# Axial attention on Trainium2: the value products of two key blocks issued together, after every second head

## The chip, the cores and the metric

One core of one Trainium2 chip runs the whole program. The metric is the device time of one execution in microseconds. The kernel before takes 4145.64 us (median of three runs, 4143.83 to 4145.86 us).

## The reference, cut to what matters

The program is a two-layer encoder applied to a prompt of 512 tokens and a sample of 1024 tokens. The change lies in the attention of the second layer only, where every token sees every token of its own group (the prompt or the sample):

```
q, k, v = split(x @ w_in)                # 16 query heads, 4 key/value heads, 64 wide
q, k = rms_norm and 2-D rotary           # per head
def attend(qi):                          # a block of 128 queries
    s = einsum('bqkgd,bskd->bkgqs', qi, k).astype(float32) * scale
    p = softmax(s, axis=-1)
    return einsum('bkgqs,bskd->bqkgd', p, v)
```

Everything is float32 at the interface.

## The kernel before, in words

The program is written engine by engine with semaphores; each engine runs its instructions in the order in which the code issues them, and nothing else sets the order. The attention stage is the function `axial_attention` (L1517). It goes over twelve tiles of 128 queries: four for the prompt (512 keys, the **short group**) and eight for the sample (1024 keys, the **long group**). A tile has 16 heads in two **sets** of eight (`SET`, `side` 0 and 1), so there are 8 sets in the short group and 16 in the long one.

For one head the work is this:

- TensorE, `qk` (L1582): scores of 128 queries against all keys, into one of two PSUM tiles `s_ps[n % 2]`; two or four matmuls with 512 columns.
- VectorE, `top` (L1627): the negative row maximum, from PSUM.
- ScalarE, `exps` (L1664): exponential and row sum. VectorE, `invert` (L1631): the reciprocal of the sum. ScalarE, `norm` (L1669): the probabilities `p`, scaled.
- TensorE, `turn` (L1590): `p` is transposed into the PSUM tile `t_ps`, one 128x128 block for each 128 keys, four or eight of them. There is one `t_ps`.
- VectorE, `copy` (L1638): `t_ps` goes to SBUF, into `pT`, which has a half for each side.

When all eight heads of a set are transposed, the products with the values follow, `pv` (L1597): for each block `k` of 128 keys two matmuls, one for each of the two value heads of the side, 64 weight columns and 512 moving columns (four heads at once), added up in `o_ps[side]` over the key blocks. They are spread over the heads of the next set. ScalarE's `out` (L1673) takes the result away, once per set.

The eight PSUM banks of the core are all taken: four by the two `s_ps` of 1024 columns, two by `t_ps`, one each by the two `o_ps`.

The order on the three engines, for the step of head `n` of a set, with `AHEAD` = 2:

- TensorE (`run`, L1603): `qk` of head n+2, `turn` of head n, then, if there is a set before this one in its group and n is below the number of key blocks, `pv` of block n of the set before.
- VectorE (`run`, L1640): `top` of head n, `copy` of head n-2, `invert` of head n.
- ScalarE (`run`, L1676): `exps` of head n, `norm` of head n, and `out` at n = 2.

The waits that matter here: `turn` waits for the probabilities of its head and for the copy of the head before it (`pT_ready`), since both use `t_ps`; `qk` of head n+2 waits for the exponentials of head n, which free `s_ps`.

```
pe.wait_ge(p_ready, number(tile, side, n + 1))
pe.wait_ge(pT_ready, number(tile, side, n + 1))
for k in range(nk // P):
    last = nc.tensor.transpose(t_ps[:, k * P:(k + 1) * P], ...)
```

`schedule` (L1534) calls `run` for the sets of a group in turn; the first set of each group has no set before it and so no value products among its heads, and the last set's products come in one piece behind it (L1616).

Of the kernel before, what the change touches and what calls it, by code (L numbers as in the profile page):

```python
# [14 lines left out]
P = 128  # L15
# [1501 lines left out]
def axial_attention(c, m, keys, values, cat):  # L1517
# [5 lines left out]
    with c.stage():  # L1523
# [22 lines left out]
        def set_before(tile, side):  # L1546
            return (tile, 0) if side == 1 else (tile - 1, 1)

        def number(tile, side, n=0):

            return tile * AX_H + (side * SET + n)

        with c.block() as block:

            @block.sync
            def _(sp):
                sp.dma_start(ident[:], m["ident"]).then_inc(loaded, 16)
                with sp.Fori(0, TILES) as t:
                    for side in range(2):

                        sp.wait_ge(scores, number(t, side, SET))
                        sp.dma_start(q[:, side, :].bitcast(F32), m["qT_parts"][bass.ds(t * P, P), side * SET * P:(side + 1) * SET * P]).then_inc(q_in[side], 16)

            @block.tensor
            def _(pe):
                pe.sem_inc(scores, 2 * SET)
                pe.sem_inc(pT_done, NB)
                pe.sem_inc(pv_done, 2)
                pe.wait_ge(loaded, 16)
                for g in range(len(SEQ)):  # L1570
                    nk, first = SEQ[g], GROUP_FIRST[g]

                    def qk(tile, side, n):
                        if n >= SET:
                            tile, side, n = (tile, 1, n - SET) if side == 0 else (tile + 1, 0, n - SET)
                        if n == 0:
                            pe.wait_ge(q_in[side], tile * 16 + 16)
                        pe.wait_ge(expd, number(tile, side, n + 1))
                        for b in range(nk // HALF):
                            at = first * P + b * HALF  # L1580
                            for part in range(2):
                                last = nc.tensor.matmul(s_ps[n % 2][:, b * HALF:(b + 1) * HALF], q[:, side, n * P:(n + 1) * P],  # L1582
                                                        keys[:, 2 * (2 * side + n // SHARE) + part, at:at + HALF], start=(part == 0), stop=(part == 1))
                        last.then_inc(scores, 1)

                    def turn(tile, side, n):
# [3 lines that stand above are left out]
                            last = nc.tensor.transpose(t_ps[:, k * P:(k + 1) * P], p[:, n % NB, k * P:(k + 1) * P], ident[:])  # L1590
                        last.then_inc(pT_done, 1)

                    def pv(tile, side, k):
                        if k == 0:
                            pe.wait_ge(o_out, tile * 2 + side + 1)
                        for kv in range(2):
                            last = nc.tensor.matmul(o_ps[side][DH * kv:DH * (kv + 1), :], values[:, first + k, (2 * side + kv) * DH:(2 * side + kv + 1) * DH],  # L1597
                                                    pT[:, side, k, SHARE * kv:SHARE * (kv + 1), :].rearrange("p h n -> p (h n)"),
                                                    start=(k == 0), stop=(k == nk // P - 1))
                        if k == nk // P - 1:  # L1600
                            last.then_inc(pv_done, 1)

                    def run(tile, side, before, at_last):  # L1603
                        for n in range(SET):
                            if not (at_last and n + AHEAD >= SET):
                                qk(tile, side, n + AHEAD)
                            turn(tile, side, n)
                            if before and n < nk // P:

                                pv(*set_before(tile, side), n)  # L1610

                    for n in range(AHEAD):
                        qk(first, 0, n)
                    schedule(pe, g, run)
                    pe.wait_ge(pT_ready, number(first + GROUP_TILES[g], 0, 1))
                    for k in range(nk // P):  # L1616
                        pv(first + GROUP_TILES[g] - 1, 1, k)

            @block.vector
            def _(v):  # L1620
                v.sem_inc(pT_ready, 1)
                for g in range(len(SEQ)):
                    nk, first = SEQ[g], GROUP_FIRST[g]

                    def top(tile, side, n):
                        v.wait_ge(scores, number(tile, side, n + 1 + 2 * SET))
                        nc.vector.tensor_reduce(col[:, n % NB, 0:1], s_ps[n % 2][:, 0:nk], AX.X, ALU.max, negate=True).then_inc(top_ready, 1)  # L1627

                    def invert(tile, side, n):
                        v.wait_ge(expd, number(tile, side, n + 3))  # L1630
                        nc.vector.reciprocal(col[:, n % NB, 2:3], col[:, n % NB, 1:2]).then_inc(inverse, 1)  # L1631

                    def copy(tile, side, n):
                        v.wait_ge(pT_done, number(tile, side, n + 1 + NB))
                        if n == 0:

                            v.wait_ge(pv_done, tile * 2 + side + 1)
                        nc.vector.tensor_copy(pT[:, side, 0:nk // P, n, :], t_ps[:, 0:nk].rearrange("p (k n) -> p k n", k=nk // P)).then_inc(pT_ready, 1)  # L1638

                    def run(tile, side, before, at_last):  # L1640
                        for n in range(SET):
                            top(tile, side, n)
                            if n >= AHEAD:
                                copy(tile, side, n - AHEAD)
                            elif before:
                                copy(*set_before(tile, side), n - AHEAD + SET)
                            invert(tile, side, n)
                        if at_last:
                            for n in range(SET - AHEAD, SET):
                                copy(tile, side, n)  # L1650

                    schedule(v, g, run)

            @block.scalar
            def _(act):
                act.sem_inc(expd, 2)
                act.sem_inc(o_out, 2)
                for g in range(len(SEQ)):
                    nk, first = SEQ[g], GROUP_FIRST[g]

                    def exps(tile, side, n):
                        act.wait_ge(top_ready, number(tile, side, n + 1))
                        act.wait_ge(pT_done, number(tile, side, n + 1))
                        nc.scalar.activation(p[:, n % NB, 0:nk], s_ps[n % 2][:, 0:nk], ACT.Exp, bias=col[:, n % NB, 0:1],  # L1664
                                             accum_out=col[:, n % NB, 1:2]).then_inc(expd, 1)

                    def norm(tile, side, n):
                        act.wait_ge(inverse, number(tile, side, n + 1))
                        nc.scalar.activation(p[:, n % NB, 0:nk], p[:, n % NB, 0:nk], ACT.Copy, scale=col[:, n % NB, 2:3]).then_inc(p_ready, 1)  # L1669

                    def out(tile, side):
                        act.wait_ge(pv_done, tile * 2 + side + 3)
                        nc.scalar.activation(cat[:, SHARE * side:SHARE * (side + 1), bass.ds(tile * P, P)],  # L1673
                                             o_ps[side][:].rearrange("p (j n) -> p j n", j=SHARE), ACT.Copy).then_inc(o_out, 1)

                    def run(tile, side, before, at_last):  # L1676
                        for n in range(SET):
                            exps(tile, side, n)
                            norm(tile, side, n)
                            if n == AHEAD and before == 2:  # L1680

                                out(tile - 1, side)

                    schedule(act, g, run)
                    for side in range(2):
                        out(first + GROUP_TILES[g] - 1, side)
# [150 lines left out]
```

## Time and profile before

| | us |
|---|---|
| median of three runs | 4145.64 |
| the profiled execution, its time | 4145.14 |
| the profiled execution, first to last instruction (span) | 4143.4 |
| TensorE matmul busy | 3563.4 (86%) |
| VectorE busy | 2640.1 (64%) |
| ScalarE busy | 2021.5 (49%) |
| mean granted TensorE clock over the span | 0.921 |
| attention stage: transposes (L1590), first to last start | 2308.5 to 2817.8 |

The attention stage takes about an eighth of the span. The page's shares are averages over stages of quite different kinds, so the stage has to be read by itself, in the timeline and in the list of waits cut to its time.

### The profile page before, as it was taken

Reading aid. Unit: us, or ns where it says so; the run is one execution under the profiler, and the core shown is the slowest. Engines: PE = TensorE matmul, PEld = TensorE weight load, DVE = VectorE, ACT = ScalarE, POOL = GpSimd, SP = SyncE. Lnnn points to the kernel's source line nnn. Section 1 sums busy time; section 2 is a strip of 40 time slices with the busy share of each in tenths; the row PEclk is TensorE's granted clock in tenths of the full one; section 3 lists DMA queues with packets and bytes.
Section 4 is the critical chain, followed back from the end, with each engine's and each line's share of the span. In section 5 each row is a group of like instructions: output and inputs, shape, how many; then the busy total and the mean of one; then the engine's idle time right before and its main releaser. Section 6 shows DMA issues by size and latency. Waiting matters only on the chain. (4 is left out here: it accounts for less than half of the span.)

```text
span 4143.4 us, 55637 instructions
## 1 busy us (share of the span) xinstructions
PE 3563.4 (86%) x19780; PEld 2883.9 (70%) x19780; DVE 2640.1 (64%) x3849; ACT 2021.5 (49%) x2725; POOL 608.0 (15%) x552
## 2 busy tenths in 40 slices
PE   8997675791999999996999689997928999999990
PEld 6885553681999999996454356654828999999980
DVE  1116997457676666774565678884575667666666
ACT  1113554221666666663233678783215666666650
POOL 0003765001011111110111000000001111111103
PEclk9998777895999999998999899998968999999995
DMA  2000000424777777874221100003336777777743
GB/s 106 31 26 27 18 13 1 128 107 133 251 249 243 251 242 246 254 242 129 113 84 66 47 26 20 20 20 94 120 103 221 243 248 254 248 251 242 241 152 139
DMA packets 359326, 585.25 MB, mean 141 GB/s; under 512 B 17217, under 2 KB 283457, under 8 KB 357697
## 3 DMA queue, kind: packets, MB, share of 16 engines
q1 hardware_dynamic: 331072, 480.23, 34.5%
q0 software_dynamic: 14336, 50.34, 5.5%
q10 hardware_dynamic: 13824, 53.48, 3.2%
q8 instruction: 54, 0.88, 0.1%
q14 instruction: 40, 0.32, 0.0%
HBM read 505.36 MB, written 78.64 MB: 141 GB/s over the span
## 5 line engine op out<-in xcount | busy, mean ns | idle before, releaser
L1078 PE MATMUL h_ps<-xT,high 128*128 128x384 f32 x3584 | 1066.6, 360 | 2.7 <-DVE xT L1200 2.7
L1196 DVE TENSOR_TENSOR low<-raw,high 128x2048 fp32r<-128x2048 f32 x384 | 876.9, 2284 | 148.3 <-ACT high L1140 148.3
L1079 PE MATMUL h_ps<-xT,low 128*128 128x192 f32 x3584 | 906.1, 253 | 0.0
L1140 ACT ACTIVATE high<-raw 128x2048 fp32r<-128x2048 f32 x384 | 732.9, 1909 | 283.5 <-PE yp_ps L1111 176.5
L1079 PEld LDWEIGHTS h_ps<-xT,low 128*128 128x128 f32 x3584 | 685.2, 191 | 1.3
L1078 PEld LDWEIGHTS h_ps<-xT,high 128*128 128x128 f32 x3584 | 675.9, 189 | 5.0 <-issue 3.5
L1245 DVE TENSOR_TENSOR gate_up<-h_ps,cross 128x384 f32<-128x384 f32 x256 | 142.7, 558 | 309.3 <-ACT cross L1159 309.3
L406 POOL TENSOR_TENSOR conv<-conv,product 128x497 f32<-128x497 f32 (+14 forms) x240 | 245.4, 1059 | 438.0 <-ACT product L574 438.0
L1003 POOL TENSOR_TENSOR still<-still 128x1 f32<-128x1 f32 x96 | 25.6, 267 | 1705.0 <-DVE work L1262 1297.0
L1381 PE MATMUL qkv_ps<-w_in,xT 128*128 128x512 f32 x576 | 255.6, 600 | 8.7 <-ACT xT L1401 6.9
L1159 ACT ACTIVATE cross<-h_ps 128x384 f32<-128x384 f32 x256 | 125.5, 490 | 278.8 <-PE h_ps L1082 278.7
L1627 DVE TENSOR_REDUCE col<-s_ps 128x1 f32<-128x1024 f32 (+1 forms) x192 | 200.4, 1044 | 79.6 <-PE s_ps L1582 79.1
L1664 ACT ACTIVATE p<-s_ps,col 128x1024 f32<-128x1024 f32 (+1 forms) x192 | 186.5, 971 | 59.0 <-DVE col L1627 59.0
L1669 ACT ACTIVATE p<-p,col 128x1024 f32<-128x1024 f32 (+1 forms) x192 | 193.5, 1008 | 44.2 <-DVE col L1631 44.2
L1582 PE MATMUL s_ps<-keys,q 128*128 128x512 f32 x640 | 201.4, 429 | 13.8 <-DMA q<-rows_qT_parts 11.4
L1582 PEld LDWEIGHTS s_ps<-keys,q 128*128 128x128 f32 x640 | 107.2, 191 | 146.0 <-issue 130.2
L1381 PEld LDWEIGHTS qkv_ps<-w_in,xT 128*128 128x128 f32 x576 | 108.5, 192 | 141.7 <-issue 127.2
L1102 PE MATMUL y_ps<-low,hT 128*128 128x512 f32 x512 | 204.1, 399 | 0.0
L1101 PE MATMUL y_ps<-high,hT 128*128 128x512 f32 x512 | 204.0, 398 | 0.0
L1107 PE MATMUL yp_ps<-high,hT 128*128 128x512 f32 x512 | 201.9, 394 | 0.0
L1111 PE MATMUL yp_ps<-low,hT 128*64 128x512 f32 x512 | 201.7, 394 | 0.0
L1638 DVE COPY pT<-t_ps 128x1024 f32<-128x1024 f32 (+1 forms) x192 | 198.9, 1036 | 4.1 <-PE t_ps L1590 4.1
(206 smaller groups left out, 6489.6 us busy)
## 6 DMA issues: line engine op xcount, KB each, us to landing
raw<-moe_w_gate SPq DMA_DIRECT2D x128, 1024.0 KB, 5.2
raw<-moe_w_up SPq DMA_DIRECT2D x128, 1024.0 KB, 7.7
raw<-moe_w_down SPq DMA_DIRECT2D x128, 1024.0 KB, 6.9
rows_x<-x ACTq DMA_DIRECT2D x36, 512.0 KB, 2.6
x<-x SPq DMA_DIRECT2D x24, 512.0 KB, 3.4
rows_acc<-ax ACTq DMA_DIRECT2D x24, 512.0 KB, 2.9
r<-rows_acc SPq DMA_DIRECT2D x24, 512.0 KB, 3.3
rows_qT_parts<-qT ACTq DMA_DIRECT2D x12, 1024.0 KB, 3.9
```

Source lines behind the costliest of these rows:

```text
L406: pool.tensor_tensor(conv[:, i:i + 1, lo:hi], conv[:, i:i + 1, lo:hi], product[:, at % RING:at % RING + 1, lo + step:hi + step], ALU.add). ...
L1078: nc.tensor.matmul(ps, wh[:, n, k, :], xT[:, u, k, :, :].rearrange("p s n -> p (s n)"), start=(k == 0), stop=False)
L1079: nc.tensor.matmul(ps[:, 0:SLOTS], wl[:, n, k, :], xT[:, u, k, 0, :], start=False, stop=False)
L1101: nc.tensor.matmul(y_ps[:, cols], hT[:, f, SC + 2 * PC:2 * SLOTS], wh[:, j, cols], start=False, stop=False)
L1102: nc.tensor.matmul(y_ps[:, cols], hT[:, f, 0:SC], wl[:, j, cols], start=False, stop=end)
L1107: return nc.tensor.matmul(yp_ps[:, cols], hT[:, f, SC:SC + 2 * PC], wh[:, j, cols], start=first, stop=end)
L1111: return nc.tensor.matmul(yp_ps[0:PC, cols], hT[:, f, SC:SLOTS], wl[:, j, cols], start=False, stop=False)
L1140: nc.scalar.activation(split_view(high, at), piece_view(at), ACT.Copy).then_inc(high_ready, 1)
L1196: nc.vector.tensor_tensor(split_view(low, at), piece_view(at), split_view(high, at).bitcast(F32), ALU.subtract).then_inc(low_ready, 1)
L1381: last = nc.tensor.matmul(qkv_ps[:, n * HALF:(n + 1) * HALF], xT[:, k * P:(k + 1) * P], w[:, k, n * HALF:(n + 1) * HALF], start=(k == 0), ...
L1582: last = nc.tensor.matmul(s_ps[n % 2][:, b * HALF:(b + 1) * HALF], q[:, side, n * P:(n + 1) * P], keys[:, 2 * (2 * side + n // SHARE) + pa ...
L1627: nc.vector.tensor_reduce(col[:, n % NB, 0:1], s_ps[n % 2][:, 0:nk], AX.X, ALU.max, negate=True).then_inc(top_ready, 1)
```

## The change

TensorE's order alone is written otherwise: the value products are no longer issued one key block after each head, but two key blocks after each odd head (blocks 0 and 1 after head 1, 2 and 3 after head 3, and so on); after an even head there are none. Each block's matmuls, their operands, the order in which a sum is added up, all buffers and all semaphores stay as they are.

```
                             turn(tile, side, n)
-                            if before and n < nk // P:
-
+                            if before and n % 2 == 1 and n < nk // P:
+
+                                pv(*set_before(tile, side), n - 1)
                                 pv(*set_before(tile, side), n)
```

In the rows below `s_ps` are the scores of a head (`qk`), `t_ps` the transposes (`turn`), `o_ps` the value products (`pv`; x2 is one key block, one matmul for each of two value heads).

TensorE, long group, two heads in the middle of the last set, before and then after the change:

```order
L1582 MATMUL s_ps_261<-keys,q 128x512 x4
L1590 MATMUL t_ps<-ident,p 128x128 x8
L1597 MATMUL o_ps_264<-pT,values 64x512 x2
L1582 MATMUL s_ps_262<-keys,q 128x512 x4
L1590 MATMUL t_ps<-ident,p 128x128 x8
L1597 MATMUL o_ps_264<-pT,values 64x512 x2
```

```order
L1582 MATMUL s_ps_261<-keys,q 128x512 x4
L1590 MATMUL t_ps<-ident,p 128x128 x8
L1582 MATMUL s_ps_262<-keys,q 128x512 x4
L1590 MATMUL t_ps<-ident,p 128x128 x8
L1597 MATMUL o_ps_264<-pT,values 64x512 x4
```

Between the transposes of the even head and those of the odd one only the scores of one head are left; between those of the odd head and the next even one stand both blocks of products and the scores of one head.

TensorE, short group, the first four heads of a set, before and then after:

```order
L1582 MATMUL s_ps_261<-keys,q 128x512 x2
L1590 MATMUL t_ps<-ident,p 128x128 x4
L1597 MATMUL o_ps_264<-pT,values 64x512 x2
L1582 MATMUL s_ps_262<-keys,q 128x512 x2
L1590 MATMUL t_ps<-ident,p 128x128 x4
L1597 MATMUL o_ps_264<-pT,values 64x512 x2
L1582 MATMUL s_ps_261<-keys,q 128x512 x2
L1590 MATMUL t_ps<-ident,p 128x128 x4
L1597 MATMUL o_ps_264<-pT,values 64x512 x2
L1582 MATMUL s_ps_262<-keys,q 128x512 x2
L1590 MATMUL t_ps<-ident,p 128x128 x4
L1597 MATMUL o_ps_264<-pT,values 64x512 x2
```

```order
L1582 MATMUL s_ps_261<-keys,q 128x512 x2
L1590 MATMUL t_ps<-ident,p 128x128 x4
L1582 MATMUL s_ps_262<-keys,q 128x512 x2
L1590 MATMUL t_ps<-ident,p 128x128 x4
L1597 MATMUL o_ps_264<-pT,values 64x512 x4
L1582 MATMUL s_ps_261<-keys,q 128x512 x2
L1590 MATMUL t_ps<-ident,p 128x128 x4
L1582 MATMUL s_ps_262<-keys,q 128x512 x2
L1590 MATMUL t_ps<-ident,p 128x128 x4
L1597 MATMUL o_ps_264<-pT,values 64x512 x4
```

Here there are four key blocks, so the products sit behind heads 0 to 3 before and behind heads 1 and 3 now; heads 4 to 7 have none in either kernel.

VectorE's order is the same in both; a head's step in the short group:

```order
L1627 TENSOR_REDUCE col<-s_ps_261 128x1
L1638 COPY pT<-t_ps 128x4x128
L1631 RECIPROCAL col<-col 128x1
L1627 TENSOR_REDUCE col<-s_ps_262 128x1
L1638 COPY pT<-t_ps 128x4x128
L1631 RECIPROCAL col<-col 128x1
```

A copy of transposes stands behind the row maximum of the head two further on.

## Rows read from the trace of the kernel before

**Rows 1.** The page's head: the span of the profiled execution.

```profile
span 4143.4 us, 55637 instructions
```

**Rows 2.** Busy time by window; length, then PE, PEld, DVE, ACT, POOL, clock, DMA.

```profile
2460.13:2811.94 351.81, 351.81 (x1872) 211.20 (x1873) 294.73 (x352) 281.56 (x366) 0.00 (x0) 1.00 0.06 20
```

**Rows 3.** Waits between 2480 and 2815 us: us in total, times, longest.

```profile
DVE col L1627 <- PE s_ps L1582: 38.4, 111, 0.3
...
PE t_ps L1590 <- DVE pT L1638: 0.7, 1, 0.7
```

**Rows 4.** Timeline, long group with products, TensorE: start us, us, instruction.

```profile
2463.17 1.04 PE L1590 MATMUL t_ps<-ident,p 128*128 128x128 f32 x8
2464.13 1.08 PE L1597 MATMUL o_ps<-pT,values 128*64 128x512 f32 x4
2465.14 1.19 PE L1582 MATMUL s_ps<-keys,q 128*128 128x512 f32 x4
2466.17 1.04 PE L1590 MATMUL t_ps<-ident,p 128*128 128x128 f32 x8
```

**Rows 5.** Timeline of the same stretch, VectorE.

```profile
2463.37 1.22 DVE L1627 TENSOR_REDUCE col<-s_ps 128x1 f32<-128x1024 f32 x1 [0.52 <-PE s_ps L1582]
...
2464.51 1.21 DVE L1638 COPY pT<-t_ps 128x1024 f32<-128x1024 f32 x1
...
2465.86 0.16 DVE L1631 RECIPROCAL col<-col 128x1 f32<-128x1 f32 x1
```

**Rows 6.** Timeline, long group, its first set, which has no products among its heads.

```profile
2447.34 1.06 PE L1590 MATMUL t_ps<-ident,p 128*128 128x128 f32 x8 [0.56 <-DVE pT L1638]
2447.42 1.21 DVE L1627 TENSOR_REDUCE col<-s_ps 128x1 f32<-128x1024 f32 x1
...
2448.16 1.17 PE L1582 MATMUL s_ps<-keys,q 128*128 128x512 f32 x4
...
2448.54 1.21 DVE L1638 COPY pT<-t_ps 128x1024 f32<-128x1024 f32 x1
...
2449.90 1.06 PE L1590 MATMUL t_ps<-ident,p 128*128 128x128 f32 x8 [0.56 <-DVE pT L1638]
```

**Rows 7.** Timeline, weight loads of the last set's products, first and last of fourteen pairs.

```profile
2819.97 0.14 PEld L1597 LDWEIGHTS o_ps<-pT,values 128*64 128x64 f32 x2 [0.28 <-issue]
...
2825.55 0.14 PEld L1597 LDWEIGHTS o_ps<-pT,values 128*64 128x64 f32 x2 [0.29 <-issue]
```

**Rows 8.** Timeline, one set of the short group, TensorE, heads 0, 1, 4 and 5.

```profile
2337.18 0.63 PE L1590 MATMUL t_ps<-ident,p 128*128 128x128 f32 x4 [0.54 <-DVE pT L1638]
2337.74 1.08 PE L1597 MATMUL o_ps<-pT,values 128*64 128x512 f32 x4
2338.75 0.73 PE L1582 MATMUL s_ps<-keys,q 128*128 128x512 f32 x2
2339.32 0.60 PE L1590 MATMUL t_ps<-ident,p 128*128 128x128 f32 x4
...
2339.85 1.08 PE L1597 MATMUL o_ps<-pT,values 128*64 128x512 f32 x4
...
2345.63 0.60 PE L1590 MATMUL t_ps<-ident,p 128*128 128x128 f32 x4
2345.99 0.71 PE L1582 MATMUL s_ps<-keys,q 128*128 128x512 f32 x2
2347.27 0.63 PE L1590 MATMUL t_ps<-ident,p 128*128 128x128 f32 x4 [0.57 <-DVE pT L1638]
```

**Rows 9.** Timeline, ScalarE taking a set's result out of PSUM.

```profile
2608.43 0.58 ACT L1673 ACTIVATE cat<-o_ps 128x512 f32 x1
```

**Rows 10.** Busy time by window, columns as above: two stretches with waits of TensorE.

```profile
2450.00:2460.00 10.00, 7.88 (x48) 5.88 (x48) 9.56 (x12) 9.21 (x12) 0.00 (x0) 1.00 0.15 52
2423.00:2426.00 3.00, 1.16 (x9) 0.75 (x7) 1.91 (x4) 2.50 (x5) 0.00 (x0) 0.88 0.51 175
```

**Rows 11.** Timeline, products of the short group's last set, behind the second of them.

```profile
2427.57 5.88 PE L1597 MATMUL o_ps<-pT,values 128*64 128x512 f32 x16 [0.78 <-DVE pT L1638]
```

## The prediction, made before the change was run

> **What bounds the kernel now.** The change touches TensorE's order in the attention stage alone, so I read that stage. First the span [rows 1], to have the sum's base. Then the busy time by window: in the long group, once products are issued (2460.13 to 2811.94 us), TensorE is busy for 351.81 of 351.81 us, at a granted clock of 1.00 (2.4 GHz), VectorE for 294.73 and ScalarE for 281.56 [rows 2]. That makes 117 heads of 3.007 us, and in the list of waits TensorE waited once for a copy in this stretch, for 0.7 us, while VectorE waited 111 times for scores, 38.4 us in all [rows 3]. So here TensorE's own work sets the time and every wait for it is hidden. The timeline then gives the head's parts, start to start: transposes 0.96, products 1.01, scores 1.03, together 3.00 us [rows 4].
>
> How near the next bound is, the first set of the long group shows, which has no products: there the transposes come every 2.56 us and each waits 0.56 us for VectorE's copy [rows 6]. There is one `t_ps`, so a set of transposes can't start before the copy of the head before is done. With a block of products and one of scores in between, 2.04 us, that copy is covered. The question is what covers it when the products are not there.
>
> **The change, part by part.** No instruction is added or taken away. Of each pair of heads, the even one loses its products and the odd one has two blocks.
>
> *The odd head.* From its transposes to those of the next even head TensorE now does: transposes 0.96, two blocks of products, scores 1.03 [rows 4]. A second block behind the first costs what products cost in an unbroken row: thirteen steps of one pair of weight loads take 5.58 us, 0.43 us each, and a block is two of these, 0.86 us, against 1.01 for a block between other work [rows 7, 4]. Transposes that had to wait are slower to give way by 0.03 us (0.56 to the products against 0.53 in the short group) [rows 8]. Sum: 0.96 + 0.03 + 1.01 + 0.86 + 1.03 = 3.89 us. The copy of the odd head is well covered by 2.90 us of other work.
>
> *The even head.* From its transposes to those of the odd head stands one block of scores, but the odd head's transposes wait for the even head's copy. VectorE first does the row maximum of the head two further on, which starts 0.20 us after the transposes do, and the copy starts 1.34 us after them [rows 4, 5]. From the start of a copy that is waited for to the next transposes it is 1.36 us [rows 6]. So 1.34 + 1.36 = 2.70 us. The short group has this very place already: head 4 follows a head with products and has none itself, and its transposes start 1.64 us before those of head 5, which waited 0.57 us [rows 8].
>
> *The sum, long group.* A pair takes 2.70 + 3.89 = 6.59 us, against 2 x 3.007 = 6.01: 0.58 us more. Fifteen of the sixteen sets have products among their heads, four pairs each, 60 pairs: +34.8 us. The last pair of the last set has no scores to issue and would gain nothing either; I count it like the others.
>
> *The sum, short group.* Before, heads 0 to 3 of a set take 8.45 us from the first transposes to those of head 4 [rows 8]. Now an even head takes 1.64 and an odd one 0.53 + 0.03 + 1.01 + 0.86 + 0.57 (the scores, 2338.75 to 2339.32) = 3.00 us, together 4.64, twice 9.28 us [rows 7, 8]: +0.83 a set, seven sets, +5.8 us. Heads 4 to 7 stay as they are.
>
> *What goes with it at no cost.* The last block of a set is issued behind the same head as before (7, or 3 in the short group), so the sum is ready for `out` at the same step, and nothing waits for a block that starts later. ScalarE's copy of a result takes 0.58 us [rows 9]; it stands behind the normalising of head 2 and delays the exponentials of head 3, which are wanted only after the 3.89 us of the odd head; without that cover it would cost 20 x 0.58 = 11.6 us. VectorE needs 2.49 us from the start of a row maximum to that of the reciprocal [rows 5], and has the two heads' worth of 6.59 us for it; it will stand idle behind the odd head, since the scores of the next head but one come only after both blocks. q's loads are once a set and wait for nothing that moves.
>
> Total +40.6 us on the 4145.1 us of the profiled execution (span 4143.4 and 1.7 us around it; the runs' median is 0.5 us above it): **4186 us**.
>
> *Bounds.* The unknown is the even head. Not below: were the copy to start at the very end of the transposes, 0.96 us behind their start, the step is 0.96 + 1.36 = 2.32 us and a pair 6.21, +0.20: 12 us, and with the short group +18 us, 4163 us. Above: with ScalarE's 11.6 us uncovered, 4198 us. I take 2.70, because the same sequence in the short group is in the trace with the wait the same reckoning gives.
>
> **A rule that speaks for the change.** The trace shows that entering and leaving the products costs time. Transposes give way to scores 0.36 us after their start and to products after 0.53 [rows 8], 0.17 us more, and a block among other work takes 0.15 us more than one in a row [rows 4, 7]. Each pair of heads now enters and leaves once less, about 0.32 us. The Trainium skill, TensorEngine Tiling (Array Packing), section Key Properties, says that a change of tiling mode drains the array; the products have 64 weight columns and everything around them 128, and by that rule the trace agrees, and the change would be a gain of the size worked out under the first rival. Its size is inside my sum where it counts: the 0.15 is in the odd head's 3.89, while the 0.17 falls into the even head's wait and is lost there.
>
> **The rivals.**
>
> *Faster: the copy does not hold the even head, the switches saved are kept.* For it: they are real, and VectorE is busy for 84% only [rows 2]. A pair would be, for the long group, 0.79 (transposes to scores: 2447.34 to 2448.16, less the 0.03 of a wait [rows 6]) + 1.03 + 0.96 + 1.87 + 1.03 = 5.68, 0.33 less; for the short group 0.36 + 0.57 + 0.53 + 1.87 + 0.57 = 3.90 against 4.22, 0.32 less: 60 x 0.33 + 14 x 0.32 = 24 us, 4121 us. It decides at 1.82 us (0.79 + 1.03): only if the copy is done by then after the start of the even transposes does TensorE go on without a stop. Against it: the rows give 2.70, and 2.32 at the least. 4 in 100.
>
> *No change to speak of: gain and wait cancel.* That needs an even step of some 2.1 us. It would come about if the wait overlapped the weight loads of the odd head's transposes and these then ran faster. Against: those that waited gave way later, not earlier [rows 8]. 4145 us, within 8 us either way; 3 in 100.
>
> *Slower still: the granted clock falls.* Where TensorE was busy 1.16 of 3.00 us the clock went to 0.88, and the sixteen product instructions behind it took 5.88 us against the 3.44 of full clock [rows 10, 11, 7]. With one such fall for each of the fifteen sets, 15 x 2.4 = 37 us on top: 4223 us. Against: at 7.88 busy in 10.00 us it stayed at 1.00 [rows 10], and the pairs will be busy for about 5.9 of 6.6. 3 in 100.
>
> **How the numbers follow.** The forecast, each odd head's transposes held by the even head's copy, 90 in 100. The range goes from its lower bound to its upper one, 4163 to 4198 us, and leaves the three rivals out, 1 in 10. About 0.2% (8 us) is what a measurement of this kernel can tell from no change. Slower by more: 90 and 3 in 100; within it 3; faster 4.
>
> **What would show it.** In the long group's timeline the transposes should come at steps of 2.70 and 3.89 us by turns, with a wait of some 0.7 us for VectorE's copy before every odd head: by the end of the scores (0.79 + 1.17 of busy time) to 2.70. The waits of TensorE for the copy between the first products and the last should be about 60 x 0.7 = 43 us in place of 0.7 [rows 3]; VectorE's wait for scores should grow, to about 1.3 us before each even step. The product instructions should stand eight in a row, 1.9 us, and the clock stay at 1.00. TensorE's stage should end some 40 us later, and all stages behind it take as long as before. The prediction is wrong if the even step is near 1.8, if the products' block of eight takes the 2.0 us of two single ones or more, or if a third wait, for probabilities or for the exponentials, stands in the list with more than a few us.

## The result, and the profile after

The changed kernel takes 4179.20 us (median of four runs, 4175.95 to 4185.95) against 4144.77 us for the kernel before in the same runs (4143.83 to 4145.86). The ratio is 1.0085, 95% interval 1.0068 to 1.0103: it is slower by about 34 us, by medians. The profiled execution took 4185.95 us with a span of 4184.2 us, 40.8 us more than the span before [rows 1]; the sum in the prediction was made for that execution. How far runs of one kernel differ is taken up at the end.

The long group's timeline after the change, TensorE and VectorE, one pair of heads (start us, us, engine, line, instruction; the matching rows before are [rows 4, 5]):

```profile
2505.44 1.03 PE L1590 MATMUL t_ps<-ident,p 128*128 128x128 f32 x8
2505.64 1.22 DVE L1628 TENSOR_REDUCE col<-s_ps 128x1 f32<-128x1024 f32 x1 [1.34 <-PE s_ps L1582]
2506.23 1.17 PE L1582 MATMUL s_ps<-keys,q 128*128 128x512 f32 x4
2506.78 1.21 DVE L1639 COPY pT<-t_ps 128x1024 f32<-128x1024 f32 x1
...
2508.14 1.07 PE L1590 MATMUL t_ps<-ident,p 128*128 128x128 f32 x8 [0.74 <-DVE pT L1639]
...
2509.14 1.94 PE L1597 MATMUL o_ps<-pT,values 128*64 128x512 f32 x8
...
2510.73 0.16 DVE L1632 RECIPROCAL col<-col 128x1 f32<-128x1 f32 x1
...
2511.01 1.19 PE L1582 MATMUL s_ps<-keys,q 128*128 128x512 f32 x4
...
2512.04 0.27 PE L1590 MATMUL t_ps<-ident,p 128*128 128x128 f32 x1
```

The transposes start at 2505.44, 2508.14 and 2512.04 us (the last row is cut by the window's end): steps of 2.70 and 3.90 us where there were two of 3.0. Before the odd head's transposes TensorE stands still for 0.74 us until the copy of the even head is done, and that copy started 1.34 us behind the even head's transposes, after a row maximum. The two blocks of products stand in one piece of 1.94 us.

Busy time by window over the long group, from the first pair's odd head to that of the last pair but one (columns as in [rows 2]):

```profile
2468.57:2851.34 382.77, 339.52 (x1857) 208.32 (x1857) 288.13 (x349) 278.28 (x362) 0.00 (x0) 1.00 0.05 18
```

TensorE was busy without a gap before [rows 2]; now it is busy for 339.52 of 382.77 us, still at a granted clock of 1.00 (2.4 GHz). Those are 58 pairs of 6.60 us with 5.85 us of work each, where a pair had 6.01 before. What it does takes less time than before, and the waits more than eat that up. The list of waits between 2480 and 2850 us:

```profile
ACT p L1665 <- DVE col L1628: 74.5, 56, 1.5
DVE col L1628 <- PE s_ps L1582: 71.7, 57, 1.4
...
PE t_ps L1590 <- DVE pT L1639: 41.8, 56, 0.7
...
PEld s_ps L1582 <- ACT p L1665: 32.5, 40, 0.8
```

TensorE waits for the copy 56 times, 0.75 us each, where it was once before [rows 3], and VectorE waits for scores about half as often as before but 1.26 us each time. Both engines lose time to each other in the same pair. VectorE has its copy and its reciprocal done at 2510.89 us and then waits for scores, which start at 2511.01 because both blocks of products stand ahead of them; TensorE has nothing to do while the even head's copy ends. The last row is put down as a wait of the weight loads for the exponentials that free `s_ps`. It costs nothing here: the products run until the scores start (2509.14 to 2511.01), with no idle time of the matmuls between them.

The short group, TensorE, heads 2 to 4 of the set that answers to [rows 8]:

```profile
2342.55 0.60 PE L1590 MATMUL t_ps<-ident,p 128*128 128x128 f32 x4
2342.90 0.72 PE L1582 MATMUL s_ps<-keys,q 128*128 128x512 f32 x2
2344.18 0.63 PE L1590 MATMUL t_ps<-ident,p 128*128 128x128 f32 x4 [0.56 <-DVE pT L1639]
2344.74 1.94 PE L1597 MATMUL o_ps<-pT,values 128*64 128x512 f32 x8
2346.61 0.73 PE L1582 MATMUL s_ps<-keys,q 128*128 128x512 f32 x2
2347.17 0.60 PE L1590 MATMUL t_ps<-ident,p 128*128 128x128 f32 x4
```

Here the steps are 1.63 and 2.99 us. The last products of the stage start at 2865.9 us; before they started at 2826.0. The first transposes start at 2308.5 in both. So 39.9 of the 40.8 us lie in this stage.

### The profile page after: what moved, and what is told of

Its sections match the earlier page's. It is cut to its first block and busy times, and to the rows that moved or that the text cites. A ratio compares the mean times of both kernels' runs of the same rounds, so it can differ in the third digit from the quotient of the medians.

```text
span 4184.2 us, 55637 instructions
## 1 busy us (share of the span) xinstructions
PE 3554.7 (85%) x19780; PEld 2882.9 (69%) x19780; DVE 2634.4 (63%) x3849; ACT 2020.5 (48%) x2725; POOL 607.3 (15%) x552
## 5 line engine op out<-in xcount | busy, mean ns | idle before, releaser
L1590 PE MATMUL t_ps<-ident,p 128*128 128x128 f32 x1280 | 175.3, 276 | 77.7 <-DVE pT L1639 77.5
L1590 PEld LDWEIGHTS t_ps<-ident,p 128*128 128x128 f32 x1280 | 142.6, 141 | 136.5 <-issue 93.1
```

## The experiments

Ten kernels were run. The times are medians; "before" is the kernel before in the same batch (4142.4 us in the first four, 4143.6 in the next four, 4143.2 in the last two).

### Pairs in the long group alone

```
-                            if before and n < nk // P:
+                            if before and g == 0 and n < nk // P:
                                 pv(*set_before(tile, side), n)
+                            if before and g == 1 and n % 2 == 1:
+                                pv(*set_before(tile, side), n - 1)
+                                pv(*set_before(tile, side), n)
```

> Products in pairs in the long group only; the short group as in the kernel before. Theory (the even head's copy holds the odd head's transposes, 0.58 us a pair in the long group, 0.42 a pair in the short one): +35 us on the kernel before, about 4179 by the profiled execution, that is 6 us less than the full change. Rival (the loss comes from the group change or from the stage's ends, not from the pairs): the loss would not split as 60 pairs to 14, and this kernel would stand nearer to the kernel before than +25 us.

Measured: 4181.06 us, ratio 1.0091 (1.0074 to 1.0108), by medians +39 us on the kernel before, span of the profiled execution 4173.4 us. By medians it is no faster than the change, where 6 us less were expected: +39 against +34 us, in different batches. The medians, over a range of 6 us in each, can't show the short group's 6 us. The traces can: from the long group's first head behind its first set (2457.59 us here, 2466.01 in the change, 2460.13 before) to the last transposes (2848.9, 2857.5, 2817.9) it is 391.3 us here, 391.5 in the change and 357.8 before. The long group costs 33.5 and 33.7 us. The two spans differ by 10.8 us: 8.4 lie ahead of the long group's second set, and 2.2 behind the stage (1316.1 us from the last products to the end here, 1318.3 in the change), where the code is the same. The loss splits as 60 pairs to 14 (33.6 to 5.9 us in the traces), and the rival is out. Of the 8.4 us that the change is later at that head, 5.9 are the short group's pairs (against the kernel before); the rest, 2.5, is put down to the clock, see the end.

### Four blocks together in the long group

```
-                            if before and n % 2 == 1 and n < nk // P:
+                            if before and g == 1 and n % 4 == 3:
+                                for k in range(n - 3, n + 1):
+                                    pv(*set_before(tile, side), k)
```

(the short group in pairs as in the change)

> Long group: four key blocks of products after heads 3 and 7; short group in pairs as in the change. Theory (copy wait): of four heads three have no cover, steps 2.70, 2.57, 2.57 us, the fourth 0.99 + 1.01 + 3 x 0.86 + 1.03 = 5.61 us, 13.45 us against 13.18 of the change, +0.27 x 30 = 8 us on top of the change, up to 16 if VectorE's chain delays it more. Rival (what counts is how often TensorE enters and leaves the products): one entry and exit less for each four heads, 30 x 0.32 = 10 us below the change.

Measured: 4201.93 us, ratio 1.0142 (1.0125 to 1.0159). By medians that is 59.5 us on the kernel before, where the change has 34; by the profiled spans it is 15.3 us on the change (4199.5 against 4184.2). The rival expected 10 us less than the change. TensorE over four heads:

```profile
2522.24 1.07 PE L1590 MATMUL t_ps<-ident,p 128*128 128x128 f32 x8 [0.74 <-DVE pT L1641]
...
2524.84 1.07 PE L1590 MATMUL t_ps<-ident,p 128*128 128x128 f32 x8 [0.60 <-DVE pT L1641]
...
2527.80 1.06 PE L1590 MATMUL t_ps<-ident,p 128*128 128x128 f32 x8 [0.97 <-DVE pT L1641]
2528.80 3.65 PE L1597 MATMUL o_ps<-pT,values 128*64 128x512 f32 x16
2532.38 1.19 PE L1582 MATMUL s_ps<-keys,q 128*128 128x512 f32 x4
2533.41 1.03 PE L1590 MATMUL t_ps<-ident,p 128*128 128x128 f32 x8
```

Four blocks go at 3.58 us, just the 1.01 + 3 x 0.86 of the reckoning, and the three heads without products each wait. The third step is 2.96 us, not 2.57: there ScalarE's `out` (0.58 us) stands ahead of the exponentials that VectorE's reciprocal waits for. In the other half of a set, which has no `out`, it is 2.60 and 2.90 by turns; at 2.90 a row maximum starts 0.2 us late, and the trace shows nothing that it waited for. With products so far away even this small step is on the path; the change's pairs still hide it.

### Half of the copy left out

In both kernels VectorE copies the first four transposed blocks only, and the products read those for all eight; half of the long group's probabilities is left out.

```
-                        nc.vector.tensor_copy(pT[:, side, 0:nk // P, n, :], t_ps[:, 0:nk]...
+                        nc.vector.tensor_copy(pT[:, side, 0:4, n, :], t_ps[:, 0:HALF]...
-                                                    pT[:, side, k, SHARE * kv:SHARE * (kv + 1), :]...
+                                                    pT[:, side, k % 4, SHARE * kv:SHARE * (kv + 1), :]...
```

With the change's order:

> The change, but VectorE copies only the first four of the eight transposed blocks of a long head (half of the probabilities is left out; the products of the other four key blocks read these four again), so the copy takes about 0.68 us in place of 1.21. Every order, wait and matmul is as in the change. Theory (copy wait): the even step goes from 2.70 to 1.34 + 0.83 = 2.17 us, 60 x 0.53 = 32 us less than the change, so about +8 us on the kernel before at the profiled size of the change (+41). Rival (the pairs cost by themselves: two blocks in a row, the late start of scores, ScalarE): the copy's length does not matter, still about +35 us.

With the order before:

> The kernel before with the same half copy (half of the long group's transposed probabilities left out, in the same way). Theory: there the copy is covered by 2.04 us of products and scores, so nothing changes but the two or three copies at the very end of the group, -1 to -2 us, 4143 us. Rival (VectorE's total work limits the stage in both kernels): 128 copies x 0.53 us would show, up to 4080 us.

Measured: 4151.12 us (ratio to the kernel before 1.0018, 1.0008 to 1.0027) with the change's order, 4140.39 us (0.9996, 0.9986 to 1.0005) with the order before. The order before does not feel a copy that is 0.53 us shorter in each of 128 heads; the change's order gets back most of its loss. Its timeline:

```profile
2502.94 1.04 PE L1590 MATMUL t_ps<-ident,p 128*128 128x128 f32 x8
...
2505.11 1.06 PE L1590 MATMUL t_ps<-ident,p 128*128 128x128 f32 x8 [0.21 <-DVE pT L1638]
2506.10 1.94 PE L1597 MATMUL o_ps<-pT,values 128*64 128x512 f32 x8
```

The even step is 2.17 us, the expected value, and the wait before the odd head 0.21 in place of 0.74. This is the direct test: in its timing nothing but the length of the copy is different, and the step moves with it, by all of the 0.53 us. What is left, 8.7 us on the kernel before, is the short group (5.9) and the 0.05 us a pair that the long one still has over 6.01 (3.0). One thing the test can't separate: a shorter copy frees `t_ps` earlier and also shortens what VectorE itself has to do, and the even step holds both.

### The short group's transposes in two banks, with pairs

The short group uses one bank of `t_ps`' two, so heads can alternate between them:

```
-                        pe.wait_ge(pT_ready, number(tile, side, n + 1))
+                        two = g == 0
+                        if not (two and isinstance(tile, int) and tile * 2 + side + n == 0):
+                            pe.wait_ge(pT_ready, number(tile, side, n + (0 if two else 1)))
+                        at = HALF * (n % 2) if two else 0
```

(`at` is added to the columns of the transposes and of the copy). First on top of the change:

> The change, with the transposes of the short group alternating between the two banks of t_ps by head (the short group uses one bank of 512 columns before), so that a head's transposes wait for the copy two heads back. Long group as in the change. Theory (copy wait): with the hold gone the even step of the short group falls from 1.63 to 0.36 + 0.57 = 0.93 us and a pair from 4.63 to 3.90, 14 x 0.73 = 10 us less than the change; heads 4 to 7 stay near 1.63 us each, since there row maximum, exponentials and reciprocal form a chain. Rival (pairs cost by themselves): no step changes, the time is that of the change.

Then with the long group as before:

> The kernel before in the long group; in the short group pairs with the two alternating banks. Theory: pairs now give what the entering and leaving of the products costs, 3.90 us a pair against 4.22 before, 14 x 0.32 = 4.5 us less than the kernel before, about 4139 us by medians. Rival: pairs never gain, 4142 to 4145 us.

Measured: 4174.04 us for the first (ratio 1.0074, 1.0058 to 1.0089), 30.4 us above the kernel before, and by the spans 11.9 us less than the change (4172.3 against 4184.2); about 10 were expected, and 9.9 of the 11.9 are there by the last products (2856.0 against 2865.9 us). The second takes 4138.48 us, ratio 0.9986, interval 0.9977 to 0.9995, 5.1 us less than the kernel before. The second's transposes of heads 0 to 5 of a set, and of head 0 of the next set (the products stand behind heads 1 and 3):

```profile
2335.17 0.66 PE L1593 MATMUL t_ps<-ident,p 128*128 128x128 f32 x4 [0.22 <-ACT p L1675]
...
2336.81 0.66 PE L1593 MATMUL t_ps<-ident,p 128*128 128x128 f32 x4 [0.22 <-ACT p L1675]
...
2339.83 0.60 PE L1593 MATMUL t_ps<-ident,p 128*128 128x128 f32 x4
...
2340.73 0.60 PE L1593 MATMUL t_ps<-ident,p 128*128 128x128 f32 x4
...
2343.70 0.60 PE L1593 MATMUL t_ps<-ident,p 128*128 128x128 f32 x4
...
2344.59 0.60 PE L1593 MATMUL t_ps<-ident,p 128*128 128x128 f32 x4
...
2349.68 0.66 PE L1593 MATMUL t_ps<-ident,p 128*128 128x128 f32 x4 [0.22 <-ACT p L1675]
```

The set of [rows 8] ends in the kernel before with

```profile
2352.17 0.63 PE L1590 MATMUL t_ps<-ident,p 128*128 128x128 f32 x4 [0.54 <-DVE pT L1638]
```

No step waits for a copy any more, but only one of a set's two pairs behaves as expected. Heads 2 and 3 take 0.90 and 2.97 us, 3.87 a pair, against 4.22 before and 4.62 in the change: there TensorE never waits, and one entry and exit less gives 0.35 us. Heads 0 and 1 take 1.64 and 3.02 us, 4.66 a pair, since head 1 now waits for its probabilities instead. So the four heads with products take 8.53 us, no less than the 8.45 before [rows 8]. The whole gain of a set lies in heads 4 to 7, 5.98 us against 6.54 (2345.63 to 2352.17), above all in the step of head 4, 0.89 in place of 1.64 us, where a copy held the next transposes before. The group's first set, which has no products among its heads, is shorter too, 12.89 us against 13.56 (2307.71 to 2320.60, and 2308.54 to 2322.10).

The forecast of 4139 us was met, then, with a working that the trace does not bear out: not fourteen pairs at 0.32 us. Two banks make the gain where a copy held before, and whether the pairs add anything to it is not shown: two banks with the products of one key block after each head, the kernel that would tell, was not run. This kernel is the only one of the ten that is faster than both, clear of noise.

### Products spread more thinly in the short group

```
-                            if before and n < nk // P:
+                            if before and g == 0:
+                                pv(*set_before(tile, side), n // 2, (n % 2,))
+                            if before and g == 1:
```

(`pv` takes the value heads to multiply as a third argument, one here)

> The opposite of the change, in the short group alone: the products spread more thinly, one of the two matmuls of a key block behind each of all eight heads, in place of both behind heads 0 to 3; long group as in the kernel before. Theory (a wait for the copy is what products can cover): every step is then transposes 0.53 + one matmul 0.43 + 0.15 + scores 0.57 = 1.68 us, a set 13.5 us against 15.0, seven sets, 10 us less than the kernel before although TensorE enters and leaves the products twice as often: about 4134 us. Rival (the number of entries and exits decides): 28 more of them at 0.32 us, +9 us.

Measured: 4150.63 us, ratio 1.0019 (1.0010 to 1.0028): 7 us slower, where 10 us faster was expected. No step waits for a copy here, so that part of the theory holds, but my price was wrong:

```profile
2340.34 0.60 PE L1590 MATMUL t_ps<-ident,p 128*128 128x128 f32 x4
2340.87 1.07 PE L1597 MATMUL o_ps<-pT,values 128*64 128x512 f32 x2
2341.87 0.73 PE L1582 MATMUL s_ps<-keys,q 128*128 128x512 f32 x2
2342.44 0.60 PE L1590 MATMUL t_ps<-ident,p 128*128 128x128 f32 x4
```

From the start of one matmul's records to the scores it is 1.00 us, the same as for the two matmuls of a block [rows 8: 2337.74 to 2338.75]. I had taken half. All eight steps are 2.10 us, so heads 4 to 7 go from 1.63 to 2.10, 28 x 0.47 = 13 us by the steps; in the profiled execution the short group behind its first set takes 10.9 us more (114.5 against 103.6). The span is only 5.4 us longer: the stage's first transposes start 2.6 us earlier in this run, and the clock did not fall at the change of groups (see the end), from where to the long group's second set it takes 31.8 us against 34.4. The rival's 28 further entries and exits, 9 us, would fit the total as well; the 1.00 us does not fit it, since half a block and the way out to the scores would be 0.43 + 0.15 = 0.58 us.

### Two attempts to keep pairs in the long group

All eight PSUM banks are taken there, so `t_ps` is handed over in halves instead:

```
                         for k in range(nk // P):
+                            if k == 4:
+                                last.then_inc(a_done, 1)
+                                pe.wait_ge(pT_ready, number(tile, side, n + 1))
...
-                            if not (at_last and n + AHEAD >= SET):
+                            late = g == 1 and n % 2 == 0
+                            if not late and not (at_last and n + AHEAD >= SET):
                                 qk(tile, side, n + AHEAD)
                             turn(tile, side, n)
+                            if late and not (at_last and n + AHEAD >= SET):
+                                qk(tile, side, n + AHEAD)
```

(the first half waits for its own semaphore, `a_ready`; VectorE makes two copies of 512 columns; for even n its order is two half copies, reciprocal of head n-1, row maximum, for odd n row maximum, reciprocal, two half copies)

> An attempt to keep pairs in the long group and cover the copy: t_ps is handed over in halves (four blocks each, two copies of 512 columns in place of one), for even heads the scores follow the transposes, so that two blocks of scores stand between the transposes of the even and the odd head, and VectorE copies ahead of the row maximum for even heads, behind it for odd ones. Short group as in the kernel before. Theory: no even step is held by a copy, a pair is 5.9 to 6.0 us against 6.01 before, 0 to 6 us less than the kernel before. Rival (VectorE and ScalarE's chain of row maximum, exponentials and reciprocal takes over at 2.56 us a head plus the copies): 6.2 us a pair or more, +10 us.

Measured: 4163.98 us, ratio 1.0051 (1.0037 to 1.0065), 20.4 us slower than the kernel before by medians and 14.4 us by the spans, and better than the change. The rival was right:

```profile
2505.98 1.09 PE L1597 MATMUL t_ps<-ident,p 128*128 128x128 f32 x8
2506.83 2.09 PE L1583 MATMUL s_ps<-keys,q 128*128 128x512 f32 x8
2509.34 1.09 PE L1597 MATMUL t_ps<-ident,p 128*128 128x128 f32 x8 [0.43 <-ACT p L1714]
2510.36 1.94 PE L1604 MATMUL o_ps<-pT,values 128*64 128x512 f32 x8
2512.23 0.44 PE L1597 MATMUL t_ps<-ident,p 128*128 128x128 f32 x2
```

No wait for a copy any more; the odd head waits for its probabilities instead, and the pair takes 6.25 us, by which 60 pairs give the 14.4 us of the spans. The next one moves the reciprocal ahead of the half copies:

```
+                                if before or n > 0:
+                                    invert(*at(tile, side, n - 1))
                                 move()
-                                if before or n > 0:
-                                    invert(*at(tile, side, n - 1))
                                 top(tile, side, n)
```

> As halves_long_pairs, whose trace shows TensorE's transposes of the odd head waiting 0.43 us for probabilities, because the reciprocal of the odd head stood behind the two half copies on VectorE; here it stands ahead of them. Theory (with copy and probabilities both in time, pairs keep what fewer entries and exits give): a pair takes 5.8 to 5.9 us against 6.26 there and 6.01 in the kernel before, 60 x 0.15 = 9 us less than the kernel before, about 4134 us. Rival (another link of VectorE and ScalarE's chain holds at once): 6.0 us a pair or more, no gain on the kernel before.

Measured: 4172.80 us, ratio 1.0072 (1.0058 to 1.0085), and, with the short group in two banks,

> Pairs in both groups with their covers: the long group as in halves_invert_first, the short group with the two alternating banks. Theory: the two gains add up, 9 + 4.5 = 13 us less than the kernel before, about 4130 us. Rival: as there; then only the short group's 4.5 us remain, about 4139 us or more.

4168.33 us, ratio 1.0060 (1.0046 to 1.0073). The first was expected at about 4134 us and the second at about 4130; the rival was right in both. The short group's two banks are worth 4.5 us here as well (4172.80 less 4168.33). By medians both are slower than the attempt before, the second within the range of its runs. Eight heads of the long group take 25.6 us in halves_invert_first, 6.41 a pair. Waits in the long group of halves_invert_first (2480 to 2815 us):

```profile
PEld t_ps L1597 <- DVE pT L1650: 74.3, 48, 1.7
DVE col L1644 <- ACT p L1709: 64.1, 53, 1.6
ACT p L1709 <- DVE col L1640: 62.6, 51, 1.3
...
PE t_ps L1597 <- ACT p L1714: 34.6, 52, 0.8
```

The reciprocal now waits for the exponentials (53 times, 1.2 us each) with the copies and the next row maximum queued behind it, and ScalarE waits for that maximum in turn. The two engines pass one head back and forth; whatever VectorE does in a fixed order between two links of that chain delays it. The first row names the half copy, but that copy is long done when the weight loads start (at 2511.16 us, 0.7 us behind its end); the probabilities end last, as in the last row. The half copies have a cost of their own, 0.69 and 0.68 us against 1.21, and the row maxima come two in a row. No order tried gets under the 6.01 us of the kernel before.

## Why the prediction was right

- **The bound.** TensorE's own work set the time before, and one `t_ps` with its copy was the next thing behind it. The half copy shows both: no effect on the order before, 0.53 us a pair on the change.
- **The even step.** Forecast 2.70 us, measured 2.70 (2505.44 to 2508.14). It was put together from the place of the copy behind the row maximum (1.34) and the time from a waited-for copy to the next transposes (1.36); both were read from the kernel before, and the 1.34 stands unchanged in the rows above (2506.78 less 2505.44).
- **The odd step.** Forecast 3.89, measured 3.90. The second block costs the 0.86 us read from the weight loads at the stage's end.
- **The short group.** Forecast 1.64 and 3.00, measured 1.63 and 2.99; from the same rows, 5.9 us against 5.8 in the sum.
- **The sum.** Forecast +40.6 us and 4186 us; the profiled execution took 4185.95 us, and the median 4179.2 us, in the range. The long group gave 33.7 us to its last transposes, and 34.8 were forecast for it and what follows. The steps are shown; that the total agrees to a tenth of a us is luck: the profiled execution is the slowest of the four, and 0.9 of its 40.8 us lie behind the stage.
- **What was costed at nothing.** `out` behind head 2 stayed hidden in the pairs; the four-block kernel shows the cover going, as the upper bound had it, with at most 0.36 us a set (2.96 against 2.60) in place of the bound's 0.58. The clock stayed at 1.00 throughout the long group.
- **The gain lost in the wait.** Fewer entries and exits were put at 0.32 us a pair. Where neither the copy nor the probabilities held TensorE, in the second pair of a set with two banks, the pair was 0.35 us shorter; in the first pair a wait for probabilities took the place of the wait for the copy, and the pair took 4.66 us against 4.22 before. The rule of the Trainium skill, TensorEngine Tiling (Array Packing), section Key Properties, that a change of tiling mode drains the array, agrees with the 0.35 us, and decides nothing while a wait is the bound.
- **The marks.** One of them, read by its words, speaks against the prediction: a third wait, for the exponentials, stands in the list with 32.5 us. It is one of the weight loads of the scores, behind products that were still running, and no wait of the matmuls; the steps of 2.70 and 3.90 have no place for it. The mark should have named the matmuls' waits alone. The others came as listed, VectorE's wait of 1.3 us before each even step with 1.34.
- **What was not good enough.** The forecast for the median leaned on one profiled execution; over the four runs the loss was 34 us by medians, and the difference of 6 us isn't in the sum.

## What to carry to other kernels

Work of another kind between two uses of a single buffer is its cover, and it has to be spread as evenly as the uses are: before grouping such work to save switches, add up, from one use to the next, what the copy out of the buffer takes in its engine's own order, the operation queued ahead of it included. A second buffer takes that hold away, as the short group's idle bank showed; whether grouping then pays on top of it is not shown here. And before an engine is reordered to win a fraction of a microsecond, look for the work that passes between two others, here row maximum, exponentials and reciprocal: with 2.56 us a head [rows 6], VectorE busy for 9.56 and ScalarE for 9.21 of 10.00 us [rows 10], it stood right behind TensorE's 3.01.

## What the runs showed of the hardware

- **One 64-column matmul takes as long as two.** The two products of a key block have 64 weight columns each and write different halves of the partitions. Alone, one holds TensorE for 1.00 us between transposes and scores; both together for 1.01 [rows 8]. So the two run side by side. The Trainium skill, TensorEngine Tiling (Array Packing), section Key Properties, says that different tiles can run their weight loads and matmuls in parallel; the trace agrees for these two.
- **The clock at the change of groups.** Between the groups the last short products wait for a copy, and in some executions the granted clock falls to 0.50 (1.2 GHz) behind that and in others it stays at 1.00 (2.4 GHz). Of the change and of the kernel with long pairs alone, two windows each, around the products between the groups:

```profile
2429.00:2432.00 3.00, 1.26 (x8) 0.84 (x8) 1.54 (x5) 2.06 (x5) 0.00 (x0) 0.98 0.44 161
2432.00:2435.00 3.00, 2.31 (x6) 0.77 (x8) 0.63 (x1) 0.00 (x0) 0.00 (x0) 0.50 0.00 0
```

```profile
2423.00:2426.00 3.00, 1.16 (x10) 0.74 (x9) 2.04 (x4) 2.59 (x5) 0.00 (x0) 1.00 0.55 175
2426.00:2429.00 3.00, 2.22 (x12) 0.84 (x12) 0.69 (x1) 0.00 (x0) 0.00 (x0) 1.00 0.00 0
```

The second kernel does up to here what the kernel before does, with the same share of idle time as the kernel before had at this place [rows 10, the second row], where the clock fell. It comes to the head at 2457.59 us (2460.13 before) after a first transpose at 2308.8 (2308.5): 2.8 us gained without a difference in the code. The mean clock of the change's four runs goes the same way (0.921 at 4185.95 us, 0.922 at 4179.54 and 4178.86, 0.924 at 4175.95), but other kernels' runs don't: with half_copy_pairs the slowest of ten had 0.923 (4156.17 us) and the fastest 0.921 (4145.57), with half_blocks_short the slowest of eleven had 0.924 (4157.05). So how much of the 10 us between the change's runs comes from the clock is open.
